# Differential attention in a two-layer mixer: query blocks go through the slots of the projection in pairs

## Chip, cores and metric

The kernel runs on one core of a Trainium2 chip. The metric is the device time of one execution in microseconds, the median of several runs. TensorE does the matrix products, VectorE (DVE) and ScalarE (ACT) the elementwise work, GpSimd (POOL) a few small roots, and SyncE (SP) issues the loads of weights.

## The reference, cut to what matters

A first transformer block (banded, dilated and stick-breaking attention, then a convolutional FFN) is followed by two layers, each with an FFN, a mixer and a second FFN. The mixer projects 528 tokens (512 and 16 meta tokens) to 28 tiles of 128 features and runs two groups on them, retention and differential attention. The change touches differential attention alone:

```python
for nb in range(n_blocks):
    n_keys = (nb + 1) * CHUNK
    qb = q[:, :, :, nb * CHUNK:(nb + 1) * CHUNK]
    s = jnp.einsum('bhmid,bhmjd->bhmij', qb, k[:, :, :, :n_keys]) * scale
    ...
    p = jax.nn.softmax(jnp.where(allowed, s, -1e30), axis=-1)
    a = p[:, :, 0] - lam * p[:, :, 1]
    outs.append(jnp.einsum('bhij,bhje->bhie', a, v[:, :, :n_keys]))
```

There are 4 heads and, of the 512 tokens, 4 blocks of 128 queries; each has two score maps (m = 0, 1) whose softmaxes are subtracted. One pair of a head h and a block b is called a unit here, numbered n = 4h + b, 0 to 15. A unit with block b has 128(b + 1) keys and the 16 meta keys.

## The kernel before

Features lie on partitions, tokens on columns. Each weight is split into a high and a low part, and each product is three products of such parts. The whole order of the work is written out by hand, one program per engine, with semaphores between them.

The mixer (`mixer(L)`, once per engine) goes through 28 slots p = 0 to 27, one for each tile of the projection. The tiles come in the order DV, DQ, DK for each of four heads (slots 0 to 11), then RK, RV, RQ, RG for each of four (slots 12 to 27). In a slot TensorE computes the tile in two half-units of 264 tokens, 24 matmuls each (`unit_half(p, 0)`, `unit_half(p, 1)`, L3202), and puts other work between and behind them. VectorE evicts each half from PSUM (`evict`, L2361 to L2371). Tiles of queries and keys are rotated on the way: ScalarE first copies the swapped rows of the half (`swap`, L1382; pieces of 32 rows for DQ and DK, of 64 for RK and RQ), and VectorE then uses three instructions and not one. TensorE starts a half of the next slot once the same half of this slot has been evicted (`px_free`).

A unit n of differential attention runs through two slots:

- in slot n + 4, between the halves, `d_products(n)` (TensorE, L3234): the scores, two matmuls for the meta keys and two for the others, on 64 rows each; then `d_max(n)` (VectorE, L2385 to L2394): the causal mask and the negative row maximum; `d_exps(n)` (ScalarE, L1407 to L1412): exponentials and row sums; `d_norm(n)` (VectorE, L2403 to L2411): reciprocals and the difference of the two maps into `e_prob`;
- in slot n + 5, after the first half, `d_transpose(n)` (TensorE, L3255, L3257) waits for that (`f_a`); `d_copy(n)` (ScalarE, L1421) copies the transposed block to SBUF; after the second half `d_values(n)` (TensorE, L3266, L3268) multiplies by the values, and `d_out(n)` (ScalarE, L1431, L1432) reads the output and its squares.

Units alternate between two sets of three PSUM banks (s = n % 2), and `d_products(n)` waits until `d_out(n - 2)` has read its set (`od_read`). The order within a slot is, for TensorE: half 0, transposes of n - 1, products of n, half 1, values of n - 1. For ScalarE: `swap` of half 0, `d_copy`, `d_exps`, `swap` of half 1, `d_out`, the high part of a later weight (`split_hi`). For VectorE: `d_max`, `evict` of half 0, `d_norm`, `evict` of half 1, the low part of the weight (`split_lo`).

Other work sits in fixed slots: the transposes of the value tiles (`dv_transpose`, slots 4, 5, 9, 13), the transposes back of finished heads (`d_back`, `d_upper`, `d_lower` at L2421, slots 10, 14, 18, 21), the meta tokens' own attention in the first layer (slots 15, 16, 20), and retention from slot 21 on. When the four units of a head are through, GpSimd takes the roots of the sums of squares and VectorE scales the head (`d_scale`). SyncE loads a weight tile when the one that held its buffer has been split.

Of the kernel before, what the change touches and what calls it, by code (L numbers as in the profile page):

```python
# [116 lines left out]
def program(nc, x_d, meta_d, stream_d, params_d, const1_d, const2_d, bias_lhs_d, bias_rhs_d, scratch, out_d):  # L117
    ctx = ExitStack()
    with ctx:
# [196 lines left out]
        dv_t, dv_read = sem("dv_t"), sem("dv_read")  # L316
# [179 lines left out]

        diff_units = [(h, b) for h in range(DIFF_HEADS) for b in range(NBLK)]
        ND = len(diff_units)
        SLOT_P, SLOT_T = 4, 5
        slot_dv = {4: 0, 5: 1, 9: 2, 13: 3}  # L500
        slot_tb = {10: 0, 14: 1, 18: 2}
        SLOT_TB3 = 21
# [317 lines left out]
        def _(act):  # L820
# [539 lines left out]
            def mixer(L):  # L1360
# [56 lines left out]
                def d_copy(n):  # L1417
                    h, b = diff_units[n]
                    s, nk = n % 2, P * (b + 1)
                    act.wait_ge(f_t, ND * L + n + 1)  # L1420
                    nc.scalar.activation(aT[:, s, 0:nk], ps[:, 3 * s + 1, 0:nk], ACT.Copy)  # L1421
                    src = ps[:, 3 * s + 1, 3 * P:4 * P] if b < NBLK - 1 else ps[:, 3 * s + 2, 0:P]
                    nc.scalar.activation(aT_meta[:, s, :], src, ACT.Copy).then_inc(f_read, 1)

                def d_out(n):
                    h, b = diff_units[n]
                    s = n % 2
                    if h >= 2:
                        act.wait_ge(tb_done, tb_at(L, h - 2))
                    act.wait_ge(f_o, ND * L + n + 1)  # L1430
                    nc.scalar.activation(od[:, h % 2, b, :], ps[:, 3 * s, 0:P], ACT.Identity, scale=stat[:, 24 + 4 * s:25 + 4 * s])  # L1431
                    nc.scalar.activation(state[:, s, 0, :], ps[:, 3 * s, 0:P], ACT.Square, scale=stat[:, 40 + s:41 + s],  # L1432
                                         accum_out=d_ssq[:, h % 2, b:b + 1]).then_inc(od_read, 1)
# [43 lines left out]

                for p in range(N_MIX):
                    half, s = u0 + p // 2, p % 2
                    t, n_p, n_t = order[p], p - SLOT_P, p - SLOT_T  # L1480
                    if p in roped:
                        swap(p, 0)
                    if 0 <= n_t < ND:
                        d_copy(n_t)
                    if p == SLOT_MT and L < LAYERS - 1:
                        m_copy()
                    if p in slot_tb:
                        d_upper(slot_tb[p])
                    if 0 <= n_p < ND:
                        d_exps(n_p)  # L1490
                    if p == SLOT_MP and L < LAYERS - 1:
                        m_exps()
                    retention(p, "a")
                    if p in roped:
                        swap(p, 1)
                    if 0 <= n_t < ND:
                        d_out(n_t)
                    split_hi(*following(half, s))
                    if p in slot_dv:
                        dv_copy(slot_dv[p])  # L1500
                    if p == SLOT_MT and L < LAYERS - 1:
                        m_out()
                    if p == SLOT_MTB and L < LAYERS - 1:
                        m_upper()
                    if p == SLOT_TB3:
                        d_upper(3)
                    retention(p, "b")
                    if t >= RG:
                        gate_tanh(p)
# [38 lines left out]
        def _(dve):  # L1548
# [792 lines left out]
            def mixer(L):  # L2341
# [207 lines left out]

                for p in range(N_MIX):  # L2550
                    half, s = u0 + p // 2, p % 2
                    t, n_p, n_t = order[p], p - SLOT_P, p - SLOT_T
                    if p == 0:
                        split_lo(*following(half, s))
                    if p == 1:
                        rope_tables(2)
                    if p == 3:
                        V.memset(v_meta[:, :, :], 0.0)
                        V.memset(kd_meta[:, :, :], 0.0)
                    if p == 7:  # L2560
                        rope_tables(0)
                    if 0 <= n_p < ND:
                        d_max(n_p)
                    evict(p, 0)
                    if p in slot_tb:
                        d_lower(slot_tb[p])
                    if p == SLOT_MP and L < LAYERS - 1:
                        m_max()
                    retention(p, "a")
                    if 0 <= n_p < ND:  # L2570
                        d_norm(n_p)
                    evict(p, 1)
                    retention_rest(p, "a")
                    if p == SLOT_MP and L < LAYERS - 1:
                        m_norm()
                    if 0 < p < N_MIX - 1:
                        split_lo(*following(half, s))
                    if p == SLOT_MT and L < LAYERS - 1:
                        m_scale()
                    if p == SLOT_MTB and L < LAYERS - 1:  # L2580
                        m_lower()
                    if p == SLOT_TB3:
                        d_lower(3)
                    retention(p, "b")
                    if p == N_MIX - 1:
                        split_lo(*following(half, s))
                    retention_rest(p, "b")
                    if p and order[p - 1] >= RG:
                        gate(p - 1)
                    if 0 <= n_t < ND and n_t % 4 == 3:  # L2590
                        d_scale(n_t // 4)
                gate(N_MIX - 1)
                r_stats(3)
                r_gated(2)
# [49 lines left out]
        def _(pe):  # L2644
# [535 lines left out]
            def mixer(L):  # L3180
# [39 lines left out]
                def d_products(n):  # L3220
                    h, b = diff_units[n]
                    s, nk = n % 2, P * (b + 1)
                    if b == 0:
                        tile_ready(DK + h)
                    if n >= 2:
                        pe.wait_ge(od_read, ND * L + n - 1)
                    else:
                        pe.wait_ge(px_free, 2 * N_MIX * L + 4 + 2 * n)
                    if b == NBLK - 1:
                        pe.wait_ge(dv_read, 4 * L + h + 1)  # L3230

                    def products(m, key0, key1, out):
                        rows = slice(HD * m, HD * (m + 1))
                        return T.matmul(out, mix[rows, DQ + h, P * b:P * (b + 1)], mix[rows, DK + h, key0:key1],  # L3234
                                        start=True, stop=True)
                    if b < NBLK - 1:
                        for m in range(2):
                            products(m, SEQ, T2, ps[:, 3 * s + m, 0:META])
                        for m in range(2):
                            last = products(m, 0, nk, ps[:, 3 * s + m, META:META + nk])  # L3240
                    else:
                        products(0, SEQ, T2, ps[:, 3 * s + 2, 0:META]).then_inc(m0_done, 1)
                        for m in range(2):
                            products(m, 0, nk, ps[:, 3 * s + m, 0:nk])

                        pe.wait_ge(m0_done, 4 * L + h + 1)
                        last = products(1, SEQ, T2, ps[:, 3 * s + 2, META:2 * META])
                    last.then_inc(f_s, 1)
# [135 lines left out]

                unit(u0, 0, bank(6, T2), h_hi, h_lo, range(KT), T2, step=streamed(3 + 3 * L, 5 + 3 * L, T2))
                for p in range(N_MIX):
                    n_p, n_t = p - SLOT_P, p - SLOT_T
                    if p:
                        unit_half(p, 0)
                    if 0 <= n_t < ND:  # L3390
                        d_transpose(n_t)
                    if p == SLOT_MT and L < LAYERS - 1:
                        m_transpose()
                    if p in slot_tb:
                        d_back(slot_tb[p])
                    if 0 <= n_p < ND:
                        d_products(n_p)
                    if p == SLOT_MP and L < LAYERS - 1:
                        m_products()
                    retention(p, "a")  # L3400
                    if p:
                        unit_half(p, 1)
                    if 0 <= n_t < ND:
                        d_values(n_t)
                    if p in slot_dv:
                        dv_transpose(slot_dv[p])
                    if p == SLOT_MT and L < LAYERS - 1:
                        m_values()
                    if p == SLOT_MTB and L < LAYERS - 1:
                        m_back()  # L3410
                    if p == SLOT_TB3:
                        d_back(3)
                    retention(p, "b")
# [232 lines left out]
```

## Time and profile before

| what | value |
|---|---|
| median of 3 runs | 3037.25 us (3037.1 to 3037.55) |
| profiled execution, its own time | 3036.75 us |
| its span | 3035.0 us |
| TensorE busy | 3020.6 us |
| VectorE busy | 2121.6 us |
| ScalarE busy | 1451.5 us |
| GpSimd busy | 190.2 us |
| mean granted clock of TensorE | 0.999 |

The span is what the profiler saw of the program; the time holds a little more at both ends. Busy time counts instructions from their recorded start to end; matmuls are pipelined and overlap, so a start-to-start distance tells more of TensorE than a duration. A matmul of 264 columns has a recorded duration of some 0.28 us and is followed by the next one after 0.12 us.

### The profile page before, as it was taken

How to read it: one execution, taken by the hardware profiler on the slowest of the kernel's cores; microseconds unless marked ns; L12 is line 12 of the kernel's file. 1: busy time of each engine (PE TensorE's matmuls, PEld its weight loads, DVE VectorE, ACT ScalarE, POOL GpSimd, SP SyncE). 2: the span in 40 equal slices, each digit the busy share in tenths (PEclk: the TensorE clock that was granted, in tenths of full speed). 3: DMA queues.
4: the chain of work that ended last, by engine and by line, in shares of the span. 5: the costliest groups of instructions: out<-in, count | busy, mean ns of one | idle time of the engine just before them, and what ended most of it. 6: DMA issues, size and time to landing. Idle time of an engine off the chain costs nothing.

```text
span 3035.0 us, 55718 instructions
## 1 busy us (share of the span) xinstructions
PE 3020.6 (100%) x20574; PEld 2762.9 (91%) x20574; DVE 2121.6 (70%) x3137; ACT 1451.5 (48%) x2555; POOL 190.2 (6%) x237
## 2 busy tenths in 40 slices
PE   9999999999999999999999999999999999999998
PEld 7778887888888799999999999999999999989998
DVE  5545645773576488877667788868887776778876
ACT  4454424442343365634752555535564465255542
POOL 1000000000000011100000011001110000001100
PEclk9999999999999999999999999999999999999999
DMA  4111322222222267543121477336753322247734
GB/s 162 63 63 63 104 98 99 94 93 97 97 90 97 83 173 176 145 119 98 67 66 57 139 181 181 107 112 170 176 156 112 105 67 67 71 143 190 176 105 125
DMA packets 131033, 347.94 MB, mean 115 GB/s; under 512 B 14798, under 2 KB 16334, under 8 KB 130752
## 3 DMA queue, kind: packets, MB, share of 16 engines
q1 hardware_dynamic: 103536, 292.34, 28.6%
q0 software_dynamic: 27056, 53.16, 10.4%
q8 instruction: 107, 1.75, 0.2%
q14 instruction: 46, 0.38, 0.0%
q10 hardware_dynamic: 288, 0.31, 0.0%
HBM read 343.58 MB, written 2.17 MB: 114 GB/s over the span
## 4 chain that ended last, share of the span: by engine, by line
PE 80%; issue 16%; DVE 2%; ACT 1%; POOL 1%; DVEq 0%; POOLq 0%; DMA 0%; ACTq 0%
PE ps L2659 26%; PE ps L2793 10%; PE ps L3069 9%; PE ps L3066 9%; PE ps L3067 8%; PE ps L3135 6%; PE ps L3424 3%; PE ps L2810 1%; PE ps L3117 1%; PE ps L3118 1%; PE ps L3119 1%; PE ps L2878 1%; PE ps L3202 1%; PE ps L2737 1%; PE ps L2866 0%
## 5 line engine op out<-in xcount | busy, mean ns | idle before, releaser
L825 ACT ACTIVATE w_hi<-w_raw 128x1024 fp32r<-128x1024 f32 (+1 forms) x325 | 340.6, 1048 | 580.0 <-PE ps L2659 261.5
L1554 DVE TENSOR_TENSOR w_lo<-w_raw,w_hi 128x1024 fp32r<-128x1024 f32 (+1 forms) x333 | 403.0, 1210 | 204.6 <-ACT w_hi L825 198.7
L2659 PE MATMUL ps<-h_hi,w_hi 128*128 128x512 f32 (+1 forms) x832 | 275.0, 359 | 0.6 <-DVE w_lo L1554 0.4
L2659 PE MATMUL ps<-h_lo,w_hi 128*128 128x512 f32 (+1 forms) x832 | 274.2, 358 | 0.0
L2659 PE MATMUL ps<-h_hi,w_lo 128*128 128x512 f32 (+1 forms) x832 | 272.9, 356 | 0.0
L3202 PE MATMUL ps<-h_hi,w_hi 128*128 128x264 f32 (+1 forms) x864 | 254.2, 294 | 0.4 <-DVE mix L2371 0.3
L3202 PE MATMUL ps<-h_hi,w_lo 128*128 128x264 f32 (+1 forms) x864 | 245.4, 284 | 0.0
L3202 PE MATMUL ps<-h_lo,w_hi 128*128 128x264 f32 (+1 forms) x864 | 245.1, 284 | 0.0
L1195 ACT ACTIVATE h_spare<-ps 128x264 f32<-128x264 f32 (+1 forms) x304 | 118.3, 389 | 133.8 <-PE ps L3069 133.5
L3069 PE MATMUL ps<-t_hi,w_lo 128*128 128x264 f32 (+1 forms) x608 | 173.5, 285 | 0.0
L3069 PE MATMUL ps<-h_hi,w_lo 128*128 128x264 f32 (+1 forms) x608 | 173.3, 285 | 0.0
L3067 PE MATMUL ps<-t_lo,w_hi 128*128 128x264 f32 (+1 forms) x608 | 172.9, 284 | 0.0
L3202 PEld LDWEIGHTS ps<-h_hi,w_hi 128*128 128x128 f32 x864 | 162.9, 188 | 10.9 <-issue 7.9
L3066 PE MATMUL ps<-h_hi,w_hi 128*128 128x264 f32 (+1 forms) x608 | 172.8, 284 | 0.0
L3066 PE MATMUL ps<-t_hi,w_hi 128*128 128x264 f32 (+1 forms) x608 | 172.5, 284 | 0.0
L3066 PE MATMUL ps<-t_hi,wx_hi 128*128 128x264 f32 (+1 forms) x608 | 172.1, 283 | 0.3 <-DVE wx_lo L2033 0.3
L3069 PE MATMUL ps<-t_hi,wx_lo 128*128 128x264 f32 (+1 forms) x608 | 172.4, 284 | 0.0
L2659 PEld LDWEIGHTS ps<-h_hi,w_hi 128*128 128x128 f32 x832 | 147.5, 188 | 27.3 <-DVE w_lo L1554 1.4
L3067 PE MATMUL ps<-h_lo,w_hi 128*128 128x264 f32 (+1 forms) x608 | 172.2, 283 | 0.0
L3067 PE MATMUL ps<-t_lo,wx_hi 128*128 128x264 f32 (+1 forms) x608 | 171.8, 283 | 0.0
L2659 PE MATMUL ps<-f_lo,w_hi 128*128 128x512 f32 (+1 forms) x564 | 171.7, 342 | 0.0
L2659 PE MATMUL ps<-f_hi,w_hi 128*128 128x512 f32 (+1 forms) x564 | 171.3, 342 | 0.0
(490 smaller groups left out, 8712.2 us busy)
## 6 DMA issues: line engine op xcount, KB each, us to landing
w_raw<-in_stream SPq DMA_DIRECT2D x384, 512.0 KB, 3.3
s_raw<-in_stream SPq DMA_DIRECT2D x152, 256.0 KB, 4.4
s_raw<-in_stream POOLq DMA_DIRECT2D x152, 256.0 KB, 4.0
tmp<-in_stream SPq DMA_DIRECT2D x76, 256.0 KB, 5.0
w_raw<-in_stream SPq DMA_DIRECT2D x32, 256.0 KB, 2.6
w_mix<-in_stream SPq DMA_DIRECT2D x24, 256.0 KB, 3.6
w_mix<-in_stream SPq DMA_DIRECT2D x12, 512.0 KB, 4.9
w_mix<-in_stream POOLq DMA_DIRECT2D x24, 256.0 KB, 4.8
```

The costliest lines, as they stand in the source:

```text
L825: nc.scalar.activation(w_hi[:, s, 0:n], w_raw[:, s, 0:n], ACT.Copy).then_inc(hi_done, 1)
L1195: nc.scalar.activation(copies[:, slot, :], ps[:, bank_no, 0:hn], ACT.Copy, scale=scale).then_inc(copied, 1)
L1554: V.tensor_tensor(w_lo[:, s, 0:n], w_raw[:, s, 0:n], w_hi[:, s, 0:n].bitcast(F32), ALU.subtract).then_inc(lo_done, 1)
L2659: last = T.matmul(out[:, p, :], w[:, s, j * P:(j + 1) * P], x[:, k, c0:c1], start=start and j == 0 and r == 0, stop=stop and j == len(ks) ...
L2737: last = T.matmul(outs[u][:, p, :], w[:, u, k * P:(k + 1) * P], x[:, k, c0:c1], start=k == 0 and t == 0, stop=k == KT - 1 and t == 2)
L2793: last = T.matmul(out, w[:, s, k * P:(k + 1) * P], x[:, k, 0:SEQ], start=k == 0 and r == 0, stop=k == KT - 1 and r == 2)
L3066: T.matmul(ps[:, out, 0:hn], w_up[:, c], x_up[:, k0 + j, cols], start=start and j == 0, stop=False, skip_group_check=shared)
L3067: T.matmul(ps[:, out, 0:hn], w_up[:, c], x_low[:, k0 + j, cols], start=False, stop=False, skip_group_check=shared)
L3069: last = T.matmul(ps[:, out, 0:hn], w_low[:, c], x_up[:, k0 + j, cols], start=False, stop=stop and j == KH - 1, skip_group_check=shared)
L3135: last = T.matmul(ps[:, number[name], 0:hn], w[:, d % 2, c], x[:, k, cols], start=name not in begun, stop=ends and r == 2 and D_CLOSE[p][n ...
L3202: last = T.matmul(out, w[:, s, k * P:(k + 1) * P], x[:, k, cols], start=k == 0 and r == 0, stop=k == KT - 1 and r == 2)
L3424: last = T.matmul(bank((6, 0)[s], n_out)[:, p, :], w[:, s, k * P:(k + 1) * P], x[:, k % 4, c0:c1], start=first and k == ks[0] and r == 0, ...
```

## The change

Units go in pairs (n, n + 1) with n even. Slot n + 4 (an even slot, 4 to 18) has the products of both, slot n + 5 (an odd slot, 5 to 19) the transposes of both after its first half and the value products of both after its second. In the even slots VectorE takes both maxima ahead of the eviction of half 0, the first unit's normalization between the two evictions and the second unit's after the eviction of half 1; ScalarE takes the first unit's exponentials ahead of the second `swap` and the second unit's behind it. In the odd slots ScalarE takes both copies after the first `swap` and both outputs after the second. The products of a last block (b = 3) now wait until the next head's values have been transposed and copied (`dv_read`). Nothing else changes, and no instruction is added or removed.

```diff
-        SLOT_P, SLOT_T = 4, 5
+        diff_p = {4 + n: (n, n + 1) for n in range(0, ND, 2)}
+        diff_t = {5 + n: (n, n + 1) for n in range(0, ND, 2)}
...
# ScalarE
-                    if 0 <= n_t < ND:
-                        d_copy(n_t)
+                    for n in diff_t.get(p, ()):
+                        d_copy(n)
...
-                    if 0 <= n_p < ND:
-                        d_exps(n_p)
+                    if p in diff_p:
+                        d_exps(diff_p[p][0])
...
                     if p in roped:
                         swap(p, 1)
-                    if 0 <= n_t < ND:
-                        d_out(n_t)
+                    if p in diff_p:
+                        d_exps(diff_p[p][1])
+                    for n in diff_t.get(p, ()):
+                        d_out(n)
                     split_hi(*following(half, s))
...
# VectorE
-                    if 0 <= n_p < ND:
-                        d_max(n_p)
+                    for n in diff_p.get(p, ()):
+                        d_max(n)
                     evict(p, 0)
...
-                    if 0 <= n_p < ND:
-                        d_norm(n_p)
+                    if p in diff_p:
+                        d_norm(diff_p[p][0])
                     evict(p, 1)
+                    if p in diff_p:
+                        d_norm(diff_p[p][1])
...
-                    if 0 <= n_t < ND and n_t % 4 == 3:
-                        d_scale(n_t // 4)
+                    if p in diff_t and diff_t[p][1] % 4 == 3:
+                        d_scale(diff_t[p][1] // 4)
...
# TensorE
                     if b == NBLK - 1:
-                        pe.wait_ge(dv_read, 4 * L + h + 1)
+                        pe.wait_ge(dv_read, 4 * L + min(h + 2, 4))
...
                     if p:
                         unit_half(p, 0)
-                    if 0 <= n_t < ND:
-                        d_transpose(n_t)
+                    for n in diff_t.get(p, ()):
+                        d_transpose(n)
...
-                    if 0 <= n_p < ND:
-                        d_products(n_p)
+                    for n in diff_p.get(p, ()):
+                        d_products(n)
...
                     if p:
                         unit_half(p, 1)
-                    if 0 <= n_t < ND:
-                        d_values(n_t)
+                    for n in diff_t.get(p, ()):
+                        d_values(n)
```

How this stands on the engines, in slot 10 of the first layer (tile DQ of the last head; before, products of unit 6 and transposes of unit 5; now, products of units 6 and 7). Line numbers of the changed kernel are 1 to 4 higher. ScalarE before, from the swap of half 0 to the next split (`L1382` swap, `L1421`, `L1423` copy of unit 5, `L1438` a finished head, `L1407` exponentials of unit 6, `L1431`, `L1432` output of unit 5, `L825` split):

```order
L1382 ACTIVATE tmp<-ps 32x264 x4
L1421 ACTIVATE aT<-ps 128x256
L1423 ACTIVATE aT_meta<-ps 128x128
L1438 ACTIVATE yd_hi<-ps,subw 128x512
L1407 ACTIVATE e_prob,stat<-ps,stat 128x400 x2
L1382 ACTIVATE tmp<-ps 32x264 x4
L1431 ACTIVATE od<-ps,stat 128x128
L1432 ACTIVATE state,d_ssq<-ps,stat 128x128
L825 ACTIVATE w_hi<-w_raw 128x1024
```

ScalarE now, the same stretch:

```order
L1383 ACTIVATE tmp<-ps 32x264 x4
L1439 ACTIVATE yd_hi<-ps,subw 128x512
L1408 ACTIVATE e_prob,stat<-ps,stat 128x400 x2
L1383 ACTIVATE tmp<-ps 32x264 x4
L1411 ACTIVATE e_prob,stat<-ps,stat 128x512
L1413 ACTIVATE e_prob,stat<-ps,stat 128x16
L1411 ACTIVATE e_prob,stat<-ps,stat 128x512
L1413 ACTIVATE e_prob,stat<-ps,stat 128x16
L826 ACTIVATE w_hi<-w_raw 128x1024
```

The copy and the output of unit 5 have gone to the slot before, and the exponentials of unit 7 (512 and 16 columns, twice) stand behind the second swap and ahead of the split.

VectorE before, the same slot, from the normalization of unit 6 to the split (`L2405` to `L2411` normalization, `L2361` to `L2365` eviction of half 1 with its rotation, `L1554` split):

```order
L2405 RECIPROCAL stat<-stat 128x2
L2407 TENSOR_SCALAR stat<-stat 128x1
L2408 SCALAR_TENSOR_TENSOR stat<-stat,neg_lam 128x1
L2411 SCALAR_TENSOR_TENSOR e_prob<-e_prob,stat 128x400
L2361 TENSOR_TENSOR mix<-ps,rope 128x264
L2363 TENSOR_TENSOR tmp<-tmp,rope 128x264
L2365 TENSOR_TENSOR mix<-mix,tmp 128x264
L1554 TENSOR_TENSOR w_lo<-w_raw,w_hi 128x1024
```

VectorE now, from the last instruction of unit 6's normalization to the split:

```order
L2414 SCALAR_TENSOR_TENSOR e_prob<-e_prob,stat 128x400
L2364 TENSOR_TENSOR mix<-ps,rope 128x264
L2366 TENSOR_TENSOR tmp<-tmp,rope 128x264
L2368 TENSOR_TENSOR mix<-mix,tmp 128x264
L2406 TENSOR_TENSOR stat<-stat 128x2
L2408 RECIPROCAL stat<-stat 128x2
L2410 TENSOR_SCALAR stat<-stat 128x1
L2411 SCALAR_TENSOR_TENSOR stat<-stat,neg_lam 128x1
L2414 SCALAR_TENSOR_TENSOR e_prob<-e_prob,stat 128x528
L1557 TENSOR_TENSOR w_lo<-w_raw,w_hi 128x1024
```

Unit 7's normalization (five instructions, the last on 528 columns) has come in between the second eviction and the split.

## Rows read from the trace of the kernel before

**Rows 1.** The page, part 1 (engines) and the granted clock of part 2.

```profile
PE 3020.6 (100%) x20574; PEld 2762.9 (91%) x20574; DVE 2121.6 (70%) x3137; ACT 1451.5 (48%) x2555; POOL 190.2 (6%) x237
...
PEclk9999999999999999999999999999999999999999
```

**Rows 2.** Busy time by stretch, slots 4 to 20 of both layers: us, busy (instructions).

```profile
1441.20:1580.70 139.50, 139.35 (x1153) 130.53 (x1152) 93.78 (x219) 90.59 (x267) 5.10 (x8) 1.00 0.20 65
2434.00:2570.50 136.50, 136.50 (x1127) 128.24 (x1127) 90.58 (x210) 88.44 (x255) 3.85 (x6) 1.00 0.20 67
```

**Rows 3.** TensorE's waits: who for whom, total, times, longest; first and seventh of nine.

```profile
PE ps L2766 <- DVE norm_work L1627: 1.6, 1, 1.6
...
PE ps L3202 <- DVE mix L2371: 0.3, 1, 0.3
```

**Rows 4.** Time line of TensorE, slots 10 and 11: start, us, instructions.

```profile
1494.59 0.61 PE L3266 MATMUL ps<-mix,aT 128*128 128x128 f32 x4
...
1495.17 0.37 PE L3202 MATMUL ps<-h_hi,w_hi 128*128 128x264 f32 x1
...
1498.17 0.49 PE L3255 MATMUL ps<-params,e_prob 128*128 128x128 f32 x3
1498.50 0.27 PE L3257 MATMUL ps<-params,e_prob 128*128 128x128 f32 x1
1498.70 1.34 PE L3234 MATMUL ps<-mix 64*128 64x16 f32 x8
1499.98 0.39 PE L3202 MATMUL ps<-h_hi,w_hi 128*128 128x264 f32 x1
1500.20 0.28 PE L3202 MATMUL ps<-h_lo,w_hi 128*128 128x264 f32 x1
...
1503.00 0.83 PE L3266 MATMUL ps<-mix,aT 128*128 128x128 f32 x6
```

**Rows 5.** Time line of ScalarE, slots 10 to 12: swaps and a last block's exponentials.

```profile
1494.79 1.56 ACT L1382 ACTIVATE tmp<-ps 32x264 f32<-32x264 f32 x4 [0.31 <-PE ps L3202]
...
1502.21 0.69 ACT L1410 ACTIVATE e_prob<-ps,stat 128x512 f32<-128x512 f32 x1 [1.60 <-DVE stat L2394]
...
1503.96 0.22 ACT L1412 ACTIVATION_READ_ACCUMULATOR e_prob<-ps,stat 128x1 f32 x1
...
1511.34 0.78 ACT L1382 ACTIVATE tmp<-ps 64x264 f32<-64x264 f32 x2 [0.88 <-PE ps L3202]
```

**Rows 6.** Time line of VectorE, slots 9 to 11.

```profile
1485.18 0.17 DVE L2405 RECIPROCAL stat<-stat 128x2 f32<-128x2 f32 x1 [0.78 <-ACT e_prob L1407]
...
1485.78 0.50 DVE L2411 SCALAR_TENSOR_TENSOR e_prob<-e_prob,stat 128x272 f32<-128x272 f32 x1
...
1491.68 0.43 DVE L2385 TENSOR_TENSOR ps<-ps,const 128x256 f32<-128x256 f32 x1 [2.38 <-PE ps L3234]
...
1493.09 0.42 DVE L2361 TENSOR_TENSOR mix<-ps,rope 128x264 f32<-128x264 f32 x1
...
1494.28 0.74 DVE L2421 SCALAR_TENSOR_TENSOR yd_lo<-ps,subw,yd_hi 128x512 fp32r<-128x512 f32 x1
1494.94 0.15 DVE L2405 RECIPROCAL stat<-stat 128x2 f32<-128x2 f32 x1
...
1495.53 0.64 DVE L2411 SCALAR_TENSOR_TENSOR e_prob<-e_prob,stat 128x400 f32<-128x400 f32 x1
...
1500.12 0.43 DVE L2385 TENSOR_TENSOR ps<-ps,const 128x256 f32<-128x256 f32 x1 [0.82 <-PE ps L3234]
...
1502.10 0.43 DVE L2361 TENSOR_TENSOR mix<-ps,rope 128x264 f32<-128x264 f32 x1
...
1504.21 0.16 DVE L2403 TENSOR_TENSOR stat<-stat 128x2 f32<-128x2 f32 x1 [0.84 <-ACT e_prob L1412]
...
1505.05 0.77 DVE L2411 SCALAR_TENSOR_TENSOR e_prob<-e_prob,stat 128x528 f32<-128x528 f32 x1
```

**Rows 7.** VectorE and TensorE where a half waits for an eviction, a late slot, second layer.

```profile
2611.09 0.43 DVE L2371 TENSOR_TENSOR mix<-ps,rstd 128x264 f32<-128x264 f32 x1
...
2611.57 0.39 PE L3202 MATMUL ps<-h_hi,w_hi 128*128 128x264 f32 x1 [0.28 <-DVE mix L2371]
```

More of the change, by code:

```diff
@@ L1479, in mixer @@
                     half, s = u0 + p // 2, p % 2
-                    t, n_p, n_t = order[p], p - SLOT_P, p - SLOT_T
+                    t = order[p]
                     if p in roped:
                         swap(p, 0)
-                    if 0 <= n_t < ND:
-                        d_copy(n_t)
+                    for n in diff_t.get(p, ()):
+                        d_copy(n)
                     if p == SLOT_MT and L < LAYERS - 1:
@@ L2551, in mixer @@
                     half, s = u0 + p // 2, p % 2
-                    t, n_p, n_t = order[p], p - SLOT_P, p - SLOT_T
                     if p == 0:
@@ L3386, in mixer @@
                 for p in range(N_MIX):
-                    n_p, n_t = p - SLOT_P, p - SLOT_T
                     if p:
                         unit_half(p, 0)
-                    if 0 <= n_t < ND:
-                        d_transpose(n_t)
+                    for n in diff_t.get(p, ()):
+                        d_transpose(n)
                     if p == SLOT_MT and L < LAYERS - 1:
```

## Prediction, made before the changed kernel was run

> **What bounds the kernel now.** I read the page first: TensorE is busy over the whole span and its granted clock shows the top digit in all 40 slices [rows 1]. Then the table by stretches, for the part of each mixer in which differential attention lies: TensorE busy for 139.35 of 139.50 us in the first layer and for all of 136.50 in the second, at a clock of 1.00, which is the 2.4 GHz level, while VectorE and ScalarE are busy for about two thirds [rows 2]. Then the waits of TensorE: in the whole execution the longest is 1.6 us, nine groups in all, and no line of attention (the products, the transposes, the value products) is among them [rows 3]. So the place is bound by TensorE's instruction stream, and the chain products, maximum, exponentials, normalization, transposes runs hidden beside it. The reader is to take two questions from this: does the change shorten the stream, and does the chain stay hidden.
>
> How much hides it I read from the time line of TensorE in one slot [rows 4]. A half-unit of 24 projection matmuls lasts 3.00 us from its first start to the next block's when it follows value products (1495.17 to 1498.17), 3.02 after products (1499.98 to 1503.00), and without its slow first step 24 x 2.80/23 = 2.92 (1500.20 to 1503.00 is 23 steps). One transpose takes 0.11 (three in 0.33). The products of a last block (b = 3) take 1.28 to the next start. **Before**, one unit's chain has a whole slot to hide in. **After**, two units' chains stand in it together.
>
> **What the change removes.** No instruction goes or comes: the same products, transposes, value products and vector work stand in another order. TensorE's stream changes its kind of work less often. Going from transposes to products costs 1498.50 to 1498.70 = 0.20 where a step is 0.11, so 0.09; leaving the products makes the next half 3.02 and not 2.92, so 0.10 [rows 4]. Value products cost 0.08 of a half when it follows them, but their own last pair ends that much sooner, so I leave them out. A pair now enters and leaves the products once and not twice: 0.19 saved, 16 pairs, **3.0 us**. The trace has no two blocks of products in a row. If going from one to the next costs as much as leaving and entering, nothing is saved; inside a block it costs nothing that I see, and that is the nearest row, so I take 3.0 and keep 0 as the other end. The Trainium skill (TensorEngine Tiling (Array Packing), Key Properties) says that a change of tiling mode drains TensorE; the products use 64 rows and all else 128, and by that rule the saving is the only effect of this change, which is the rival "covered" below.
>
> **What the change adds: the second unit's chain.** In an even slot p, ScalarE now takes the second unit's exponentials behind the copies for the rotation of the slot's own second half (swap, part 1), and these wait for that half's end. VectorE takes the second unit's normalization behind the eviction of that part. Let E be the start of whatever TensorE does after the second half. The transposes of the second unit are due one half-unit and the first unit's transposes later.
>
> Lags: E to ScalarE's copies 0.20 (1494.59 to 1494.79); copies 1.56 for 32-row pieces (DQ, DK), 0.78 for 64-row pieces (RK, RQ) [rows 5]. Exponentials of b = 3: 1502.21 to 1503.96 + 0.22 = 1.97; ScalarE to VectorE 0.03 (1504.18 to 1504.21). VectorE [rows 6]: maximum 1.41 (b = 2) and 1.98 (b = 3) from start to next start, an eviction with rotation 1.19, the low part of a back-transposed head 0.66, normalization 1.10 (b = 1), 1.15 (b = 2, of 1.23, as the next instruction starts 0.08 before its end), 1.61 (b = 3). VectorE to TensorE 0.05 (2611.09 + 0.43 = 2611.52, to 2611.57) [rows 7].
>
> Eight pairs per layer, by even slot, stall of the second transposes:
> - Slot 8 (b = 0, 1; DK): 0.20 + 1.56 + 0.03 + 1.19 + 1.10 + 0.05 = 4.13 after E; due at 2.92 + 0.22 = 3.14. **0.99**.
> - Slot 4, the same, but the transposes of a value tile (five, 0.55) stand between: **0.44**.
> - Slots 12 and 16 (b = 0, 1; RK): copies 0.78, so 3.35 against 3.14: **0.21**. In the first layer's slot 16 the value products of the meta tokens, eight steps of 0.11, cover it.
> - Slot 10 (b = 2, 3; DQ): ScalarE decides: 0.20 + 1.56 + 1.97 + 0.03 + 1.61 + 0.05 = 5.42; due at 2.92 + 0.44 = 3.36. **2.06**.
> - Slots 14 and 18 (b = 2, 3; RQ, with a back-transposed head): VectorE's queue decides, without a gap from the first products' end: 0.08 + 1.41 + 1.98 + 1.19 + 0.66 + 1.15 + 1.19 + 1.61 + 0.05 = 9.32; due at 1.28 + 3.02 + 2.92 + 0.44 - 0.06 = 7.60. **1.72** each.
> - Slot 6 (b = 2, 3; DV, no rotation): 0.08 + 1.41 + 1.98 + 0.03 + 1.97 + 0.03 + 1.61 + 0.05 = 7.16 against 7.60: **none**.
>
> First layer 0.44 + 0.99 + 2.06 + 0.21 + 1.72 + 1.72 = 7.14, second 0.21 more, 7.35: **14.5 us**. TensorE can't regain it, since its stream is the bound. Each term rests on some seven lags read to 0.03; I give each of the 13 stalls 0.2 either way, 2.6 together.
>
> **What the rest of the move costs: nothing.** The wait for the products' free bank (the first unit's output read) keeps one half-unit of cover, 2.92, against two reads of 0.7 on ScalarE. The stronger wait of a last block (the next head's value tile copied) is for a copy made in the odd slot before, a half-unit and a block of products earlier. The weights' split into high and low parts now stands behind the second normalization, some 2 us later on ScalarE and VectorE, and so does the load that it frees on SyncE's queue; but it is for the unit two slots on, 13 us later. If that cover were gone, a slot would wait for 1.06 + 1.23 us of splitting. The output's scaling by head moves a slot earlier, which only helps. The eviction of a half's first part, for which the next slot's first half waits, now stands behind two maxima: 0.08 + 1.41 + 1.98 + 0.43 + 0.05 = 3.95 after the first products' end, needed at 1.28 + 3.02 - 0.06 = 4.24. It holds by 0.29.
>
> **Sum.** 14.5 - 3.0 = +11.5 us. The profiled execution took 3036.75 us (span 3035.0), 0.50 below the median of the runs shown, 3037.25. So 3048.25 on its own scale, and **3048.8** beside the median.
>
> **Rivals.**
> - *Covered* (not slower): the chain is fast enough and only the saving is left, 3037.25 - 3.0 = 3034.3. For it: no wait on this chain exists today, and engines beside TensorE are a third idle. Against it: the order of ScalarE and VectorE in the even slots is fixed, and the second chain can't begin its exponentials before E + 0.20 + 1.56. It decides where the normalization ends within 3.1 to 3.4 us of E; the rows give 4.1 and 5.4. A form halfway, with half the stalls, gives 3037.25 + 7.2 - 3.0 = 3041.5, within 0.2% (6 us, about what a measurement of this kernel can tell from no change). Together 0.13.
> - *The eviction too*: the first of the two maxima now reads its banks while the second unit's products are written beside it. If that made it 0.7 longer, the 0.29 would be gone, eight pairs with b = 3 would wait 0.4 at the next half, and slots 14 and 18 of both layers 0.3 more: 3.2 + 1.2, so 3053.2. No row shows a maximum slowed by matmuls into other banks. 0.06.
> - *The clock falls*: six stalls of over 1.7 us could take the clock from 2.4 to 1.2 GHz; a half-unit after each would last up to 2.92 longer, 17.5 together, 3066. Against it: the clock stays at 1.00 in the rows though TensorE waited 1.6 us at the start [rows 1, 3]. The Trainium skill (TensorE: Matmul & The Clock Gate, Part 1) calls the slow level the default, which idleness brings back; by that rule this change is dearer than my sum. 0.03.
>
> **The numbers.** My forecast has 0.78; slower has 0.78 + 0.06 + 0.03 = 0.87, within 0.2% 0.11, and 0.02 is left for a gain that no row shows. The range starts at 3043, just above the halfway case and well below the stalls 2.6 shorter (3046.2), and ends at 3055: the saving gone (3.0), the stalls 2.6 longer, or the eviction rival.
>
> **What would show it.** In the waits of TensorE a new group, transposes waiting for VectorE's normalization, about 13 times, 14 to 15 us in total, longest about 2; slot 10 the longest, slot 6 without any. Products 16 x 0.19 cheaper. ScalarE and VectorE with the same busy time. I am wrong if that group is missing or below 6 us, if the next half waits for VectorE's eviction, or if the clock digits fall.

## The result, and the profile after

The changed kernel takes **3049.76 us** (median of 5 runs, 3049.31 to 3050.97), beside 3037.25 for the kernel before (3037.1 to 3037.72 in the same comparison). The ratio is 1.0041, 95% interval 1.0031 to 1.0052: slower by 12.5 us. The profiled execution took 3049.45 us with a span of 3047.7, against 3036.75 and 3035.0.

The page, engines and granted clock, answers to [rows 1]:

```profile
PE 3020.1 (99%) x20574; PEld 2763.1 (91%) x20574; DVE 2118.8 (70%) x3137; ACT 1451.2 (48%) x2555; POOL 190.2 (6%) x237
...
PEclk9999999999999999999999999999999999999999
```

No engine has more work than before; TensorE's recorded busy time even fell by 0.5 us while the span grew by 12.7. So the time went into waiting. The table by stretches, for the same part of both mixers as in [rows 2] (us, busy of PE, PEld, DVE, ACT, POOL, clock, DMA share, GB/s):

```profile
1442.20:1588.60 146.40, 139.63 (x1156) 132.08 (x1155) 92.84 (x218) 90.17 (x269) 6.34 (x10) 0.99 0.18 62
2441.60:2583.20 141.60, 135.29 (x1127) 128.19 (x1126) 90.07 (x210) 87.56 (x256) 5.09 (x8) 1.00 0.19 64
```

TensorE is now idle for 6.77 us of the first stretch and 6.31 of the second, where it had 0.15 and none. The first also shows a mean clock of 0.99, of which more below. TensorE's waits name the place; the first and eighth group of the list, to be read beside [rows 3]:

```profile
PE ps L3259 <- DVE e_prob L2414: 12.7, 10, 1.9
...
PE ps L3206 <- DVE mix L2374: 0.3, 1, 0.3
```

The new group is the one the prediction named: transposes (L3259) that wait for VectorE's normalization (L2414). The wait of a half for an eviction stands at 0.3, as before: the margin of 0.29 held.

The worst place is slot 11 of the first layer, the transposes of units 6 and 7. TensorE (start, us, instructions, idle before and its releaser):

```profile
1500.73 0.49 PE L3259 MATMUL ps<-params,e_prob 128*128 128x128 f32 x3
1501.07 0.27 PE L3261 MATMUL ps<-params,e_prob 128*128 128x128 f32 x1
1503.27 0.66 PE L3259 MATMUL ps<-params,e_prob 128*128 128x128 f32 x4 [1.94 <-DVE e_prob L2414]
1503.77 0.27 PE L3261 MATMUL ps<-params,e_prob 128*128 128x128 f32 x1
1503.80 0.37 PE L3206 MATMUL ps<-h_hi,w_hi 128*128 128x264 f32 x1
```

ScalarE before it, from the second swap to the end of unit 7's exponentials:

```profile
1498.04 1.57 ACT L1383 ACTIVATE tmp<-ps 32x264 f32<-32x264 f32 x4 [1.40 <-PE ps L3206]
1499.62 0.69 ACT L1411 ACTIVATE e_prob<-ps,stat 128x512 f32<-128x512 f32 x1
...
1501.37 0.21 ACT L1413 ACTIVATION_READ_ACCUMULATOR e_prob<-ps,stat 128x1 f32 x1
```

and VectorE, the normalization of unit 7:

```profile
1501.62 0.16 DVE L2406 TENSOR_TENSOR stat<-stat 128x2 f32<-128x2 f32 x1
...
1502.45 0.77 DVE L2414 SCALAR_TENSOR_TENSOR e_prob<-e_prob,stat 128x528 f32<-128x528 f32 x1
```

Read them as one chain. ScalarE sits idle for 1.40 us before the swap, which waits for the half; the exponentials are ready to run but stand behind it, and end at 1501.58. The normalization starts 0.04 later and ends at 1503.22, and the transposes start 0.05 after that. They were due 0.11 after 1501.07.

Measured in this way (distance from the last transpose of the first unit to the first of the second, less one step of 0.11), the stalls are, by odd slot, beside the prediction's term for the even slot ahead:

| slot | predicted | first layer | second layer |
|---|---|---|---|
| 5 | 0.44 | 0.45 | 0.36 |
| 7 | none | none | none |
| 9 | 0.99 | 1.03 | 1.02 |
| 11 | 2.06 | 2.10 | 1.89 |
| 13 | 0.21 | 0.24 | 0.24 |
| 15 | 1.72 | 1.88 | 1.83 |
| 17 | none, 0.21 | none | 0.25 |
| 19 | 1.72 | 1.89 | 1.84 |
| sum | 14.5 | 7.59 | 7.43 |

Together 15.0 us. The list of waits above has only 10 of the 13 and 12.7 us, since it counts from a recorded end, which lies up to 0.27 after a start.

**The clock.** The digits of the page hide a fall that a finer table shows (same columns as above, slot 15 of the first layer):

```profile
1536.00:1539.80 3.80, 1.93 (x27) 1.45 (x26) 3.50 (x9) 2.23 (x7) 0.00 (x0) 1.00 0.01 2
1539.80:1543.20 3.40, 3.40 (x21) 3.36 (x18) 0.85 (x4) 0.47 (x2) 0.00 (x0) 0.50 0.47 159
1543.20:1546.00 2.80, 2.80 (x26) 2.80 (x26) 1.18 (x5) 0.46 (x2) 0.00 (x0) 1.00 0.00 0
```

and TensorE's time line within it:

```profile
1538.39 0.66 PE L3259 MATMUL ps<-params,e_prob 128*128 128x128 f32 x4 [1.72 <-DVE e_prob L2414]
1538.88 0.27 PE L3261 MATMUL ps<-params,e_prob 128*128 128x128 f32 x1
1539.09 0.86 PE L3296 MATMUL ps<-mix 64*16 64x16 f32 x16
1539.88 0.59 PE L3206 MATMUL ps<-h_hi,w_hi 128*128 128x264 f32 x1
1540.27 0.42 PE L3206 MATMUL ps<-h_lo,w_hi 128*128 128x264 f32 x1
...
1543.30 0.28 PE L3206 MATMUL ps<-h_hi,w_hi 128*128 128x264 f32 x1
...
1544.39 0.83 PE L3270 MATMUL ps<-mix,aT 128*128 128x128 f32 x6
```

After a stall that ended at 1538.39, matmuls of 264 columns last 0.42 and not 0.28 from about 1539.8 to 1543.2, at a granted clock of 0.50 (1.2 GHz). This half takes 1539.88 to 1544.39 = 4.51 us; the same half took 3.06 before. The fall costs 1.45 us. Between the stall and this half stand the second unit's transposes and the meta tokens' products, 16 matmuls of 16 columns (L3296).

**The books.** Starts of half-units in the two time lines show where the 12.7 us of the profiled pair arose. The first half of slot 4 is already 1.04 late (1438.11 to 1439.15), before any changed instruction. It arises at the very start. TensorE's first twelve matmuls (512 columns) begin at half pace, a step of 0.85 us, and go on at 0.43; before, four steps were slow, here six. Their durations (ns, least, median and most; first and last start), before and then now:

```profile
L2766 PE MATMUL ps<-norm_work x12: 592/593/1223, 1.6 to 8.2; 128*128 128x512 f32 x12
L2770 PE MATMUL ps<-norm_work x12: 592/916/1220, 1.6 to 9.2; 128*128 128x512 f32 x12
```

This delay was 0.4 to 1.2 in the other profiled runs, and 0.4 when this same kernel was run again, so it isn't the change's. From slot 4 to the last half of slot 27 the lag grows to 7.87: 6.83 in the first mixer, of 7.59 in stalls and 1.45 at the low clock, so 2.2 were saved. The second mixer adds 5.10 (7.64 to 12.74), of 7.43 in stalls: 2.3 saved. Between the mixers 0.23 is regained. 1.04 + 6.83 - 0.23 + 5.10 = 12.74.

### The profile page after: what moved, and what is told of

Its sections match the earlier page's. It is cut to its first block, busy times and chain, and to the rows that moved or that the text cites. A ratio compares the mean times of both kernels' runs of the same rounds, so it can differ in the third digit from the quotient of the medians.

```text
span 3047.7 us, 55718 instructions
## 1 busy us (share of the span) xinstructions
PE 3020.1 (99%) x20574; PEld 2763.1 (91%) x20574; DVE 2118.8 (70%) x3137; ACT 1451.2 (48%) x2555; POOL 190.2 (6%) x237
## 3 DMA queue, kind: packets, MB, share of 16 engines
q8 instruction: 107, 1.75, 0.2%
## 4 chain that ended last, share of the span: by engine, by line
PE 80%; issue 16%; DVE 2%; ACT 1%; POOL 1%; DVEq 0%; DMA 0%; POOLq 0%; ACTq 0%; SPq 0%
PE ps L2663 26%; PE ps L2797 9%; PE ps L3073 8%; PE ps L3070 8%; PE ps L3071 8%; PE ps L3139 6%; PE ps L3427 3%; PE ps L2814 1%; PE ps L3121 1%; PE ps L3122 1%; PE ps L3123 1%; PE ps L2882 1%; PE ps L3206 1%; PE ps L2741 1%; PE ps L2870 0%
## 5 line engine op out<-in xcount | busy, mean ns | idle before, releaser
L2663 PEld LDWEIGHTS ps<-h_hi,w_hi 128*128 128x128 f32 x832 | 147.3, 188 | 27.5 <-DVE w_lo L1557 1.3
L2663 PE MATMUL ps<-f_hi,w_lo 128*128 128x512 f32 (+1 forms) x564 | 170.1, 339 | 0.0
```

What stands on the lines that cost most here:

```text
L2663: last = T.matmul(out[:, p, :], w[:, s, j * P:(j + 1) * P], x[:, k, c0:c1], start=start and j == 0 and r == 0, stop=stop and j == len(ks) ...
```

## The experiments

My theory: each stall is a place where ready work of the second chain stands, in the order of ScalarE's or VectorE's queue, behind work that waits for the next half. If so, putting the ready work first should take the stalls away with the pairing left as it is, and both queues have to give way. The rivals: one of the queues alone holds the chain; or the two chains are too long for the slot in any order. In all of these kernels the same work is done, and TensorE's order is that of the change.

### Second exponentials ahead of the second swap (ScalarE alone)

```diff
-                    if p in roped:
-                        swap(p, 1)
                     if p in diff_p:
                         d_exps(diff_p[p][1])
+                    if p in roped:
+                        swap(p, 1)
```

> The second unit's exponentials go ahead of the second swap on ScalarE; VectorE as in the change. Theory (two queues each hold the second unit back, and VectorE's normalization still stands behind the eviction that waits for that swap): nothing is won, because the swap is now late; the wait of slot 10 is 2.3 to 2.5 us instead of 2.1, slots 14 and 18 stay at 1.7 to 2.0, total waits of the transposes about as in the change, 3050 us (3049 to 3051). Rival one (ScalarE's order alone makes the stalls): the waits of slots 4, 8, 10 and 12 go, 3044 us or less. Rival two (VectorE's order alone): no difference, 3049.8.

Measured: 3052.4 us, ratio 1.0045 (1.0030 to 1.0061). Nothing gained. Waits of TensorE, then VectorE in slot 10 of the first layer:

```profile
PE ps L3259 <- DVE e_prob L2414: 14.4, 10, 2.4
```

```profile
1500.65 0.43 DVE L2364 TENSOR_TENSOR mix<-ps,rope 128x264 f32<-128x264 f32 x1 [0.63 <-ACT tmp L1383]
...
1502.67 0.77 DVE L2414 SCALAR_TENSOR_TENSOR e_prob<-e_prob,stat 128x528 f32<-128x528 f32 x1
```

The exponentials are early now, but VectorE's eviction waits for the later swap ([0.63 <-ACT tmp]), and the normalization stands behind the eviction. Slot 11 rose to 2.60, slots 15 and 19 stayed at 1.84 to 1.89; the sum of stalls is 16.8, 1.8 more than in the change. This run's profile has two falls of the clock. With the longer stalls and a second fall the time lies above the 3049 to 3051 us expected.

### Second normalization ahead of the second eviction (VectorE alone)

```diff
-                    if p in diff_p:
-                        d_norm(diff_p[p][0])
+                    for n in diff_p.get(p, ()):
+                        d_norm(n)
                     evict(p, 1)
-                    if p in diff_p:
-                        d_norm(diff_p[p][1])
```

> The second unit's normalization goes ahead of the second eviction on VectorE; ScalarE as in the change. Theory: the exponentials are still behind the swap, so slot 10 keeps its wait (2.1 us), slots 4, 8 and 12 lose 0.13 each and slots 14 and 18 about 0.4 to 0.6 each: 3 us less than the change, 3047 us. Rival one (ScalarE's order alone): no difference, 3049.8. Rival two (VectorE's order alone): all waits go, 3033 us.

Measured: 3046.76 us, ratio 1.0029 (1.0018 to 1.0040), so 3 us better than the change; the stalls in its profile are 3.4 us shorter in sum. VectorE in slot 10:

```profile
1501.46 0.16 DVE L2406 TENSOR_TENSOR stat<-stat 128x2 f32<-128x2 f32 x1 [1.31 <-ACT e_prob L1413]
...
1502.29 0.77 DVE L2414 SCALAR_TENSOR_TENSOR e_prob<-e_prob,stat 128x528 f32<-128x528 f32 x1
```

Here VectorE itself waits 1.31 us for the exponentials, which still stand behind the swap: slot 11 kept its 2.09. Slots 15 and 19 of the first layer fell only from 1.88 to 1.31: in slot 14 VectorE waits 0.53 us for the exponentials, so ScalarE's order is the next bound there. The sum of stalls is 11.6, with one fall of the clock.

### Both moves together

> Both moves together. Theory: the second chain no longer waits for the slot's second half at all; waits remain in slots 10, 14 and 18 only (the low part of a finished head still stands ahead of the normalizations on VectorE), 0.5 to 0.7 us each, six in all, 3.8 us; against 14.5 us of waits that is about 12 us less than the change: 3036 to 3038 us, no different from the kernel before. Both rivals (one queue alone) would give no more here than their own move gave.

Measured: 3036.94 us, ratio 0.9998 (0.9989 to 1.0007): level with the kernel before. The two moves gave nothing and 3 us alone, and 12.8 together. Waits, and TensorE in slot 11:

```profile
PE ps L3257 <- DVE e_prob L2414: 3.2, 6, 0.6
```

```profile
1499.68 0.27 PE L3259 MATMUL ps<-params,e_prob 128*128 128x128 f32 x1
1500.48 0.66 PE L3257 MATMUL ps<-params,e_prob 128*128 128x128 f32 x4 [0.53 <-DVE e_prob L2414]
```

Six stalls of 0.7 are left, in slots 11, 15 and 19, each behind a slot with a back-transposed head. So the chains aren't too long for the slot, and it isn't one queue alone; both rivals fall; the next version takes five of the six away.

### Both moves, and the back-transposed head after the normalizations

In slots 10, 14 and 18 VectorE still splits the low part of a finished head (`d_lower`, 0.66) ahead of the normalizations. It is put behind them (in slot 14 of the first layer ahead of the eviction, in the others behind it):

```diff
-                    if p in slot_tb:
-                        d_lower(slot_tb[p])
...
+                    early = p == SLOT_MP - 1 and L < LAYERS - 1
+                    if p in slot_tb and early:
+                        d_lower(slot_tb[p])
                     evict(p, 1)
+                    if p in slot_tb and not early:
+                        d_lower(slot_tb[p])
```

> As the one before, and the low part of a finished head behind the normalizations on VectorE. Theory: no wait of the transposes is left over 0.1 us, no new wait, and the time is that of the kernel before less the saving in TensorE's stream: 3034.3 us if the saving is the 3.0 us of the prediction, 3031.6 us if it is the 5.6 us that the two traces give (15.8 us of waits and 1.45 us of slow clock against 11.65 us of difference in the two mixers). If pairing saves nothing in the stream, 3037.3.

Measured: **3033.15 us**, ratio 0.9985 (0.9976 to 0.9994), against 3037.51 for the kernel before in the same comparison. This is the version that beats both, by 4.4 us against the kernel before. One stall of 0.39 is left in it (slot 15 of the first layer), and no fall of the clock. TensorE in slots 10 and 11:

```profile
1490.59 2.23 PE L3239 MATMUL ps<-mix 64*128 64x16 f32 x16
1492.74 0.39 PE L3207 MATMUL ps<-h_hi,w_hi 128*128 128x264 f32 x1
...
1498.67 0.49 PE L3260 MATMUL ps<-params,e_prob 128*128 128x128 f32 x3
1499.00 0.27 PE L3262 MATMUL ps<-params,e_prob 128*128 128x128 f32 x1
1499.14 0.66 PE L3260 MATMUL ps<-params,e_prob 128*128 128x128 f32 x4
1499.64 0.27 PE L3262 MATMUL ps<-params,e_prob 128*128 128x128 f32 x1
1499.66 0.37 PE L3207 MATMUL ps<-h_hi,w_hi 128*128 128x264 f32 x1
```

With the stalls out of the way the saving can be measured. By half-unit starts the first mixer is 1.85 shorter with the stall of 0.39 in it, the second 2.50: **4.75 us**, 0.30 for each of 16 pairs, and not 3.0. The same working (stalls and low clock, less what the two mixers lost) gives 4.1 to 5.0 us in the profiles of the other versions, 4.5 in the change. The 5.6 us of the expectation rested on 15.8 us of waits, which are 15.0 when measured as above. From start to next start, for the first pair of the first layer:

| a pair of b = 0 and 1 | before | now | difference |
|---|---|---|---|
| products | 0.64 + 0.86 | 1.30 | -0.20 |
| transposes | 0.31 + 0.42 | 0.47 | -0.26 |
| value products | 0.44 + 0.59 | 1.12 | +0.09 |

Over all 16 pairs the products take 3.1 us less (0.19 a pair), the transposes 2.7 less once the stalls are taken out, and the value products 1.0 more. The half-units sum to the same: those that now go straight into products take 3.10 and those that follow another half 2.90, where 3.00 was usual. The products pay back what was predicted. The transposes were left out of the prediction: their last step is 0.02 when a half follows (1499.64 to 1499.66) and 0.20 when products do [rows 4].

### The weights' low split ahead of the second normalization

The opposite test, on top of the change: more work put ahead of the normalization that already decides.

```diff
                     evict(p, 1)
                     if p in diff_p:
+                        split_lo(*following(half, s))
                         d_norm(diff_p[p][1])
...
-                    if 0 < p < N_MIX - 1:
+                    if 0 < p < N_MIX - 1 and p not in diff_p:
                         split_lo(*following(half, s))
```

> In the even slots VectorE takes the low part of the weight (and so waits for its high part on ScalarE) ahead of the second unit's normalization, 1.06 + 1.22 us of work more in the second chain; all else as in the change. Theory (each us on that chain beyond its cover is a us of time): waits in all 16 pairs, 1.3 to 4.2 us each, about 43 us in total instead of 15 to 16, so 28 to 30 us more than the change, 3078 to 3080 us without a fall of the clock; each fall of TensorE's clock to 0.5 that follows such a wait adds 1.4 to 1.5 us, and with up to 16 of them up to 3103. Rival (TensorE's time is lost to the pairing itself, and the waits only show where it would have been busy anyway): well below 3065.

Measured: 3091.38 us, ratio 1.0179 (1.0162 to 1.0196). Waits, VectorE in slot 10, TensorE in slot 11:

```profile
PE ps L3260 <- DVE e_prob L2414: 40.9, 16, 4.0
```

```profile
1508.24 1.23 DVE L1557 TENSOR_TENSOR w_lo<-w_raw,w_hi 128x1024 fp32r<-128x1024 f32 x1 [1.07 <-ACT w_hi L826]
1509.38 0.15 DVE L2406 TENSOR_TENSOR stat<-stat 128x2 f32<-128x2 f32 x1
```

```profile
1511.03 0.66 PE L3260 MATMUL ps<-params,e_prob 128*128 128x128 f32 x4 [4.01 <-DVE e_prob L2414]
```

VectorE's split waits for ScalarE's high part, and the normalization pays for both: 4.17 in slot 11 instead of 2.10. All 16 pairs stall now, 43.4 us in sum, as the theory had it. The rest is the clock, whose mean is 0.994 in this execution: within the mixers it is low in eight stretches, six of 3.4 us and two of 6.8. Four of them begin while TensorE still waits, as in slot 19 of the first layer, where the stall ends at 1591.84:

```profile
1590.70:1597.60 6.90, 5.76 (x27) 5.76 (x28) 1.35 (x4) 0.77 (x2) 0.00 (x0) 0.51 0.21 76
```

Step by step, TensorE's matmuls in the eight stretches take some 14 us longer than the same matmuls in the version with the later head. 43.4 + 14 - 4.75 = 52.7; the half-unit starts show 52.9. So the time lies between the two figures expected, for no fall and for one after every long stall, and the rival with its bound of 3065 falls.

### The changed kernel again

> The changed kernel once more, to see what of its time is the clock's. Theory: the same waits within 0.1 us each (12.7 us in ten groups as the profile counts them); falls of the clock to 0.5 of some 3.4 us at other places or in another number than in the first profile (one, in slot 15 of the first layer), at 1.4 to 1.5 us each, and the spread of its times (3049.3 to 3051.0) is about one of them. Rival (the fall belongs to that place in the program): the same single fall behind the same wait.

Measured: 3050.68 us (3047.37 to 3051.62 in 5 runs), ratio 1.0041 (1.0027 to 1.0055). The stalls are the same to 0.02, 15.05 in sum, but the clock falls twice in this profile, in slots 11 and 15 of the first layer. Around slot 11:

```profile
1500.00:1503.40 3.40, 1.47 (x14) 1.24 (x13) 2.98 (x9) 3.34 (x10) 0.00 (x0) 1.00 0.00 0
1503.40:1506.80 3.40, 3.40 (x18) 3.40 (x17) 1.44 (x4) 1.40 (x5) 0.00 (x0) 0.51 0.44 154
1506.80:1510.00 3.20, 3.20 (x29) 3.20 (x29) 0.53 (x2) 2.06 (x7) 0.00 (x0) 0.99 0.02 5
```

In the first profile the same stall (1.94 us, slot 11) was followed by matmuls of 0.28 throughout. So one and the same wait is followed by a fall in one execution and not in another. In slot 15, though, the fall came in both, so the rival that ties the fall to the place is refuted for slot 11 only. 15.05 + 2 x 1.45 - 4.75 = 13.2; the half-unit starts show 13.5, and the profiled execution stands 13.26 above the median of the kernel before. The change spans 4.25 us over its 5 runs, the kernel before 1.5 over the 8 beside it and 2.5 over the 24 of the first four experiments. One fall more or less could make up the difference, but that is argued: of the unprofiled runs only the mean clock is on record (0.998 or 0.999), too coarse to count falls.

## Why the prediction was right, and where its terms were off

- **The bound.** TensorE's stream was the bound, and what it waits goes to the end nearly one for one: stalls and low clock less 4.75 saved make 11.7 for the two mixers, and the half-unit starts lose 6.83 + 5.10 = 11.9. In the other versions the two sides agree within 0.6.
- **The stalls: right, place by place.** 13 stalls, slot 11 the longest, slot 7 without any. Predicted 14.5, measured 15.0. The largest miss is in slots 15 and 19, 1.72 against 1.83 to 1.89, a sum of lags each read to a few hundredths. Shown by the moves: in slot 11 ScalarE's order decides, in slots 15 and 19 VectorE's, as the terms had it; what the prediction didn't say is that behind each bound lies the other queue, so that neither move alone frees the chain.
- **The saving: mis-sized.** "0.19 saved, 16 pairs, 3.0 us" counted what it costs to enter and leave the products. The products measured that, 0.19 a pair, though not where it was read: the steps are saved where the second unit's products follow the first's, and the half-units, in which half of it was looked for, sum to the same. It left out the transposes, of which the last one of a pair now runs into a half and not into products: 4.75 in all, 1.75 more than taken. The Trainium skill (TensorEngine Tiling (Array Packing), Key Properties) says that a change of tiling mode drains TensorE; the runs agree in sign, with 0.19 us less a pair in the products, which are entered and left once and not twice. That draining is the reason isn't shown.
- **The price of a stall: missing a part.** "The clock falls" was a rival with 0.03, taken as all or nothing: six stalls, a half-unit of 2.92 after each, 17.5 us. What happened is a small form of it: one fall in the first profile of the change and two in the second, 1.45 us each. It should have been a term of 1.5 to 3 us. "The clock stays at 1.00 in the rows though TensorE waited 1.6 us at the start" was a misreading. That wait stands ahead of TensorE's first matmul, and the matmuls behind it began at half pace (four steps of 0.84 to 1.01 us, then 0.43). The trace of the kernel before has no record of the granted clock for its first 5.1 us, so the 1.00 printed there was not measured. And "the clock digits fall" could not show a short fall: the digits after are all 9 with one in them. The Trainium skill (TensorE: Matmul & The Clock Gate, Part 1) has the slow level as the default, which activity lifts; the runs agree that idle time brings it back, though not after each wait.
- **The errors cancel.** +0.5 in the stalls, -1.75 in the saving, +1.45 for a fall: 11.7 in place of 11.5, on the way to 3049.76 in place of 3048.8. That the total is better than its terms is luck. The 0.8 us between 11.7 and the 12.5 of the medians is not assigned: the pace at the start differs by up to 0.8 between profiles, and the falls in the median run aren't known.
- **The other rivals.** *Covered* asked that the chain be hidden. It isn't in this order, but is in another: the version with both moves and the later head gives 3033.15, beside the 3034.3 worked out for that case with the smaller saving. *The eviction too* fell: the half's wait for it is 0.3, as before.
- **Costed at nothing, and so measured:** the bank waits, the value tile of the next head and the later weight split give no new group in TensorE's waits; the only one beside the transposes is a single wait of 0.2 in retention. The stronger wait on the value tile wasn't taken away by itself.

## What to carry to other kernels

When two units are batched into one slot, follow the second unit's chain down every queue in order, and ask at each step what stands ahead of it and for which event that work waits; ready work belongs ahead of work that waits for the next tile. Where a chain passes through two in-order queues, move both: here one move gave nothing, the other 3 us, and both 12.8. A pairing whose saving is 0.3 us a pair pays only when its chain is hidden nearly everywhere: six stalls of 0.7 ate it up, and 13 stalls of 0.2 to 2.1 us turned a gain of 4.75 into a loss of 12.5.

## What the hardware showed that was not expected

Stalls of TensorE of 1.3 to 2.6 us can be followed by a fall of its granted clock from 1.00 to 0.50, and the place counts. In slot 15 of the first layer all five profiles with a stall of 1.3 us or more have a fall, 1.4 to 2.1 us after TensorE was at work again. In slot 11 of the first layer three of the same five have one, 0.8 to 1.2 us after (1503.44 after 1502.64 in the second run of the change). Without the split-first experiment and its longer stalls, four profiles have 16 more stalls of 1.1 to 2.5 us, in slot 19 of the first layer and slots 11, 15 and 19 of the second, and none is followed by a fall. What sets slot 15 of the first layer apart in the time line is the 0.8 us of small meta-token products right behind the transposes. Whether they make the difference, and what decides in which execution the wait in slot 11 is followed by a fall, was not tried and stays open.

A low stretch of 3.4 us cost 1.45 us. In the mixers the kernel before and the two versions whose stalls are at most 0.7 show none; with stalls of up to 4.2 there are eight, two of them twice as long, and four begin before the wait has ended.
